# A hybrid delta-rule and GLA decoder trunk: decay sums, decay rows and key products at the head of the even step, and another order on GpSimd

### What is the reference?

```python
proj = x @ w_in                      # 1024 -> 3608 columns
dn_qkv = silu(causal_short_conv(concat(dn_q, dn_k, dn_v), conv_w))
q = l2norm(cq) * DN_DK ** -0.5       # 4 heads of 128
k = l2norm(ck)
beta = sigmoid(dn_b)
g = -exp(dn_a_log) * softplus(dn_a + dn_dt_bias)
# chunked gated delta rule
decay = exp(G_i - G_j) where i >= j, G = cumsum(g)
lower = eye + strict(k_beta k^T * decay)
u, w = triangular_solve(lower, [v * beta, k_beta * exp(G)])
v_new = u - w @ S
o = (q * exp(G)) @ S + (q k^T * decay) @ v_new
S = S * exp(g_last) + k_dec^T @ v_new
o_dn = head_rms_norm(o) * silu(dn_z)
# gated linear attention, per-channel decay from a low-rank gate
log_f = log_sigmoid(g_r @ gate_w2 + gate_b) / 16
o_gla = head_rms_norm(gla(gq, gk, gv, log_f)) * silu(g_z)
x = layer_norm(ALPHA * x + concat(o_dn, o_gla) @ w_out)
```

### What does the change do?

The cumulative sums of g move from bank TB to bank RA and, with the decay rows and the cross products of the keys (KK), to the head of the even step on TensorE, with the first projection of the queries between rows and products; z_of, the second projection and s_and_o2 now follow them. VectorE reads the sums in a function of its own at the end of the odd step, and makes V ahead of o1_scale and state; ScalarE makes the exponentials of the decay rows ahead of zb. On GpSimd the squares of the queries move from the odd step into the even one, in two halves, one after the first joins of the solver and one after its last copy; the two norm scales and the two halo copies move from ahead of the solver to places inside it, and join is cut into two functions with the second norm scale between the two parts of join 4.

```diff
@@ -67,7 +67,7 @@
     if it % 2 == 0:
         a = (("PJ0", pre1), ("PJ1", pre1), ("Z", tok), ("CV0", pre1), ("PJ2", pre1), ("CV1", pre1),
              ("PJ3", pre1), ("VG", tok), ("XT", turn), ("ZG", tok))
-        tb = (("CUM", pre1), ("KHT", main), ("OGT", main))
+        tb = (("KHT", main), ("OGT", main))
         i0 = (("PP", pre1), ("KK", pre1))
         i1 = (("PP", pre1), ("KK", pre1))
     else:
@@ -77,7 +77,7 @@
         tb = (("KTR", pre2), ("QSUM", pre2), ("KHT", main), ("KSUM", keys), ("OGT", main), ("VTR", pre2))
         i0 = (("QK", pre2), ("L16P", pre2), ("L16Y", pre2), ("L32P", pre2), ("L64P", pre2), ("W", pre2))
         i1 = (("QK", pre2), ("L16Y", pre2), ("L32Y", pre2), ("L64Y", pre2), ("W", pre2))
-    ra = (("ZM", main), ("O2", main), ("GA", main))
+    ra = (("CUM", pre1), ("ZM", main), ("O2", main), ("GA", main))
     ro = (("O1", main), ("GO", main))
     return {"a": a, "tb": tb, "i0": i0, "i1": i1, "ra": ra, "ro": ro}
 
@@ -480,6 +480,11 @@
             def q_ap(tile, width, offset, dims):
                 return bass.AP(tile[:].tensor, offset, [[width, 64]] + dims)
 
+            def squares_q(it, half):
+                e.wait_ge(*a_read("CV%d" % half, it))
+                q = qT[:, (it // 2 + 1) % 2, 2 * half:2 * half + 2]
+                tt(sqs[:, 2 * half:2 * half + 2], q, q, ALU.mult).then_inc(S["sqq_ready"], 1)
+
             steps = [0]
 
             def stepped(ins):
@@ -512,7 +517,7 @@
                 stepped(tt(q_ap(Wq, 256, 2, [[68, 4], [16, 2], [1, 2]]), q_ap(s1, 512, 0, [[4, 4], [2, 2], [1, 2]]),
                            q_ap(s1, 512, 16, [[4, 4], [2, 2], [1, 2]]), ALU.add))
 
-            def join(s):
+            def join_first(s):
 
                 n, d = 8 // s, 2 * s * 17
                 for g in range(n):
@@ -521,6 +526,10 @@
                              q_ap(Wq, 256, 17 * s + g * d, [[0, s], [1, s], [16, s]]), ALU.mult)
                 stepped(ins)
                 pair_sums(s, n * s * s, Pq[:, 0:n * s * s], [[1, n * s * s]])
+
+            def join_second(s):
+
+                n, d = 8 // s, 2 * s * 17
                 for g in range(n):
                     ins = tt(q_ap(s1, 512, g * s * s * s, [[s * s, s], [s, s], [1, s]]),
                              q_ap(Wq, 256, g * d, [[16, s], [0, s], [1, s]]),
@@ -541,17 +550,15 @@
                         halo_out("PJ0", it)
                         halo_out("PJ1", it)
                     row_scale(c - 1)
-                    if main:
-                        norm_scale_D(c)
-                    if main:
-                        norm_scale_G(c)
-                    if stages(it + 1)[4]:
-                        halo_in("PJ0", it + 1)
-                        halo_in("PJ1", it + 1)
                     if pre1:
                         e.wait_ge(S["vq_in"], 16 * (b + 1))
                         stepped(e.tensor_copy(out=Wq[:, 1:240:34], in_=Vq[:, 1:240:34]))
                         join_pairs()
+                        e.wait_ge(*filled("tb", "KSUM", it - 1))
+                        squares_q(it, 0)
+                    if main:
+                        norm_scale_D(c)
+                    if pre1:
                         if it == -2:
                             load_w(0, Z_)
                             load_w(0, V_)
@@ -564,9 +571,18 @@
                         if it == 14:
                             e.wait_ge(*a_filled("Z", 14))
                             load_w(1, Z_)
-                        join(4)
-                        join(8)
+                        join_first(4)
+                    if main:
+                        norm_scale_G(c)
+                    if stages(it + 1)[4]:
+                        halo_in("PJ0", it + 1)
+                        halo_in("PJ1", it + 1)
+                    if pre1:
+                        join_second(4)
+                        join_first(8)
+                        join_second(8)
                         e.tensor_copy(out=Xq[:], in_=q_ap(Wq, 256, 0, [[1, 16], [16, 16]])).then_inc(S["sol_ready"], 1)
+                        squares_q(it, 1)
                 else:
                     b, k = (it + 1) // 2, (it + 3) // 2
                     if keys:
@@ -578,10 +594,6 @@
                         ins.then_inc(S["vmask_ready"], 1)
                     if keys:
                         halo_out("PJ1", it)
-                    if pre2:
-                        e.wait_ge(*a_read("CV1", it - 1))
-                        e.wait_ge(*filled("tb", "KSUM", it - 2))
-                        tt(sqs[:], qT[:, b % 2], qT[:, b % 2], ALU.mult).then_inc(S["sqq_ready"], 1)
                     if pre2:
                         halo_in("PJ2", it)
                         halo_in("PJ3", it)
@@ -895,26 +907,24 @@
                     if main:
                         o1(c)
                     if pre1:
-                        pj(it, 0, b, Q_, 0)
-                        bank_free("tb", "CUM", it)
+                        bank_free("ra", "CUM", it)
                         e.wait_ge(S["g3_ready"], b + 1)
                         for j in range(3):
-                            mm(TB[:, 0:8], maskLE_bf[:], g3[:, j, :], start=(j == 0), stop=(j == 2))
+                            mm(RA[:, 0:8], maskLE_bf[:], g3[:, j, :], start=(j == 0), stop=(j == 2))
                         for j in range(3):
-                            ins = mm(TB[:, 8:16], ones_bf[:].broadcast_to([128, 128]), g3[:, j, :], start=(j == 0), stop=(j == 2))
-                        ins.then_inc(S["tb_filled"], 1)
-                    if pre1:
+                            ins = mm(RA[:, 8:16], ones_bf[:].broadcast_to([128, 128]), g3[:, j, :], start=(j == 0), stop=(j == 2))
+                        ins.then_inc(S["ra_filled"], 1)
                         decay_rows(it, 0)
                         decay_rows(it, 1)
-                    if main:
-                        z_of(c)
-                    if pre1:
-                        pj(it, 1, b, Q_, 256)
-                    if main:
-                        s_and_o2(c)
-                    if pre1:
+                        pj(it, 0, b, Q_, 0)
                         cross(it, 0, "KK", lambda h: kT[:, h, 0:128])
                         cross(it, 1, "KK", lambda h: kT[:, h, 128:256])
+                    if main:
+                        z_of(c)
+                    if pre1:
+                        pj(it, 1, b, Q_, 256)
+                    if main:
+                        s_and_o2(c)
                     if tok:
                         token_major("Z", it, Z_)
                     if pre1:
@@ -971,7 +981,7 @@
                         conv(it, 1)
                     if pre2:
                         bank_free("tb", "QSUM", it)
-                        e.wait_ge(S["sqq_ready"], b + 1)
+                        e.wait_ge(S["sqq_ready"], 2 * b + 2)
                         for j in range(8):
                             ins = mm(TB[:, j:j + 1], sqs[:, j % 4, (j // 4) * 128:(j // 4 + 1) * 128], ones_bf[:])
                         ins.then_inc(S["tb_filled"], 1)
@@ -1127,17 +1137,17 @@
                 if it % 2 == 0:
                     b = it // 2 + 1
                     if pre1:
-                        e.wait_ge(*emptied("tb", "CUM", it))
+                        e.wait_ge(*emptied("ra", "CUM", it))
                         act(E[:, b % 2, 0:24], ein[:], AF.Exp).then_inc(S["E_ready"], 1)
-                    if main:
-                        zb_of(c)
-                    if pre1:
                         for cc_ in range(2):
                             e.wait_ge(*filled("i%d" % cc_, "PP", it))
                             for h in range(4):
                                 ins = act(ET[:, cc_, h, :], I[cc_][:, h * 128:(h + 1) * 128], AF.Exp,
                                           bias=cc[:, 4 * cc_ + h:4 * cc_ + h + 1])
                             ins.then_inc(S["i%d_read" % cc_], 1)
+                    if main:
+                        zb_of(c)
+                    if pre1:
                         raw_evac("PJ1", it)
                     if tok:
                         evac("Z", it, zD[:, n % 2], h4(a_bank("Z", it)[:, :]), AF.Silu)
@@ -1348,6 +1358,15 @@
             def statistics(c):
                 e.wait_ge(S["bn_ready"], 2 * c + 2)
                 e.bn_aggr(out=mv[:], in_=bn[:]).then_inc(S["mv_ready"], 1)
+
+            def sums_of_g(it):
+                b = it // 2 + 1
+                e.wait_ge(*filled("ra", "CUM", it))
+                e.wait_ge(S["neglbr_ready"], b + 1)
+                stt(cc[:], RA[:, 0:8], -1.0, neglbr[:], ALU.mult, ALU.subtract).then_inc(S["cc_ready"], 1)
+                e.tensor_copy(out=ein[:, 0:16], in_=RA[:, 0:16])
+                e.wait_ge(S["cc_ready"], b + 1)
+                tt(ein[:, 16:24], RA[:, 8:16], cc[:], ALU.add).then_inc(S["ra_read"], 1)
 
             def conv_weights(l, kind, k):
                 tile = CONV_TILE[kind] + 2 * k
@@ -1392,20 +1411,13 @@
                 if it % 2 == 0:
```

(44 more changed lines are left out.)

### What did one profiled run look like?

One profiled execution on the slowest core, in us unless ns is written; L12 is line 12 of the kernel. 1 busy time (PEld: TensorE's weight loads), 2 busy tenths in 40 slices (PEclk: granted clock), 3 DMA queues, 4 the chain that ended last, 5 costly groups with the idle time before them and its releaser, 6 DMA issues.

```text
span 1225.8 us, 34405 instructions; the slowest of 8 cores (1209.3 to 1225.8 us)
## 1 busy us (share of the span) xinstructions
PE 999.5 (82%) x12145; PEld 732.8 (60%) x12240; DVE 600.5 (49%) x1211; ACT 547.0 (45%) x1475; POOL 507.4 (41%) x1031
## 2 busy tenths in 40 slices
PE   3757889898989899796786688989898989988772
PEld 2535667666666666564564466666666766766541
DVE  2402546465355546345274254555555554646554
ACT  2414454453535455263352343636364545445241
POOL 5450534435162635317237154361716262433511
PEclk9877999899899999798899798989999999989896
DMA  8698231313122221616516583122222212131210
GB/s 122 100 120 121 62 76 46 84 47 70 43 57 60 53 66 43 109 38 95 110 46 89 98 147 86 47 59 54 60 68 59 55 42 71 38 75 38 57 52 35
DMA packets 134596, 85.77 MB, mean 70 GB/s; under 512 B 86528, under 2 KB 121504, under 8 KB 134432
## 3 DMA queue, kind: packets, MB, share of 16 engines
q1 hardware_dynamic: 110896, 56.18, 17.7%
q0 software_dynamic: 23536, 27.38, 16.6%
HBM read 83.13 MB, written 27.80 MB: 90 GB/s over the span
## 4 chain that ended last, share of the span: by engine, by line
PE 38%; POOL 17%; issue 14%; DMA 13%; ACT 12%; DVE 3%; SPq 1%; POOLq 1%; ACTq 0%; DVEq 0%
PE A L646 22%; PE I L646 11%; POOL s L366 10%; DMA XY<-wd 5%; DMA w<-w_in 4%; DMA wd<-Xq 3%; ACT ET L1055 3%; ACT gA L1055 2%; ACT L1055 2%; ACT og L1055 2%; DVE xr L1255 1%; PE TB L646 1%; ACT oT L1055 1%; PE RO L646 1%; PE RA L646 1%
## 5 line engine op out<-in xcount | busy, mean ns | idle before, releaser
L646 PE MATMUL A<-xT,w 128*128 128x256 bf16 (+1 forms) x2176 | 290.7, 292 | 30.7 <-ACT zD L1055 12.2
L646 PEld LDWEIGHTS A<-xT,w 128*128 128x128 bf16 (+1 forms) x2176 | 216.5, 104 | 78.9 <-issue 37.5
L646 PE MATMUL A<-w,xT 128*128 128x512 bf16 x704 | 176.5, 394 | 37.4 <-DMA w<-w_in 30.9
L646 PEld LDWEIGHTS A<-w,xT 128*128 128x128 bf16 x768 | 72.6, 101 | 109.8 <-issue 44.8
L646 PE MATMUL A<-w,oT 128*128 128x512 bf16 x481 | 119.6, 392 | 17.6 <-DMA w<-w_out 6.5
L646 PE MATMUL A<-raw,dgw 128*128 128x256 f32 x768 | 121.8, 301 | 3.3 <-issue 1.5
L646 PEld LDWEIGHTS A<-raw,dgw 128*128 128x128 f32 x768 | 103.0, 193 | 13.3 <-issue 6.0
L366 POOL TENSOR_TENSOR rs<-vv,mhalf 128x4 f32<-128x4 f32 x64 | 95.9, 1498 | 9.5 <-POOL vv L366 0.4
L1494 DVE TENSOR_TENSOR_SCAN gB<-keep,gA 128x512 f32<-128x512 bf16 x16 | 19.7, 1229 | 153.6 <-ACT gA L1055 153.6
L646 PEld LDWEIGHTS A<-w,oT 128*128 128x128 bf16 x512 | 48.0, 100 | 70.0 <-issue 26.7
L366 POOL TENSOR_TENSOR g<-sp,nA 128x8 f32<-128x8 f32 (+1 forms) x32 | 5.8, 202 | 196.0 <-ACT sp L1055 196.0
(11 more groups left out here) (182 smaller groups left out, 2146.3 us busy)
## 6 DMA issues: line engine op xcount, KB each, us to landing
xr<-x SPq DMA_DIRECT2D x32, 512.0 KB, 5.1
w<-w_in POOLq DMA_DIRECT2D x14, 1024.0 KB, 14.3
xa<-x POOLq DMA_DIRECT2D x32, 256.0 KB, 3.9
vd<-V SPq DMA_DIRECT2D x32, 256.0 KB, 2.6
XY<-wd SPq DMA_DIRECT2D x32, 256.0 KB, 4.7
x<-xr SPq DMA_DIRECT2D x16, 512.0 KB, 3.0
y<-xr SPq DMA_DIRECT2D x16, 512.0 KB, 2.6
w<-w_out POOLq DMA_DIRECT2D x4, 1024.0 KB, 18.3
```

Of the source, the lines that this page charges most:

```text
L646: return e.matmul(out, lhsT=lhsT, rhs=rhs, start=start, stop=stop)
```

### How long did it take before?

| what | value |
| --- | --- |
| median of 3 runs | 1226.36 us (1221.99 to 1253.16) |
| profiled execution, own time | 1227.33 us |
| its span on the slowest core | 1225.8 us (cores 1209.3 to 1225.8) |
| PE busy | 999.5 us, 82% |
| PE weight loads | 732.8 us, 60% |
| DVE busy | 600.5 us, 49% |
| ACT busy | 547.0 us, 45% |
| POOL busy | 507.4 us, 41% |
| granted TensorE clock, slowest core | 0.921 of full speed |
| chain that ended last | PE 38%, POOL 17%, issue 14%, DMA 13%, ACT 12% |

### Faster or slower?

The kernel now needs 3.0% less time.

The changed kernel takes 1187.65 us, the median of 6 runs (1178.71 to 1240.56), beside 1224.17 us for the kernel before, measured again with it (6 runs, 1215.04 to 1253.16). The ratio is 0.9698, with a 95% interval of 0.9637 to 0.9759: 3.0% faster, or some 37 us. The highest run of each kernel fell in a state in which one die has a lower clock; the ratios leave such runs out, the medians don't.

A forecast was written before the change was run, and what follows sets the result against it. TensorE was taken to bound the kernel through waits in its fixed order, with the solver chain as rival limit. A net 0.5 to 1.5 us in some 16 pairs, 8 to 24 us, took 1226 to about 1208 us, range 1183 to 1228.

The forecast's parts named there:

- TensorE's wait for the query squares: TensorE ahead of the query sums: its largest wait, 46.5 us in 16 waits, 2.7 us in the pair read, should go.
- the decay exponentials: TensorE's wait for them, 9.4 us in all, should go, since the projection now stands behind the decay rows.
- the turn of the outputs: GLA scale ready near 862.7, not 859.5; turn slips from 861.60 to about 863.9, a new wait of some 3 us.
- what the new head gives: Head of the even step: a wait of 0.6 us a pair goes, and V comes 1.6 us sooner.
- head start: V 1.6 us sooner, Vq there at 854.0, not 855.6; 5.4 us put into the solver eats nearly all of it.
- 3.3 us of waits that go against 3 that come: TensorE, each pair: waits of 2.7 and 0.6 us go, a new one of some 3 us comes at the turn.
- the solution 0.7 us sooner: End of the solver on GpSimd: after the work put in, the solution comes about 0.7 us sooner.
- what the squares do: GpSimd's query squares, in two halves inside and right behind the solver, should end TensorE's 46.5 us wait.
- 0.5 to 1.5 us a pair: Net gain in each of some 16 pairs, 8 to 24 us in all, the stall mostly changing its place.
- The side bet on the clock: Upper part of the gain if the low clock behind the query-sum stall goes (one projection 3.3 instead of 1.9 us).

### Why the prediction had the direction right and the size wrong

The forecast was 1208 us, 18 us faster, in a range of 1183 to 1228. The kernel took 1187.65 us against 1224.17, about 37 us faster: inside the range, and twice the gain.

**The main cause** is the new head of the even step: the sums of g, the decay rows and the products of the keys come first on TensorE. With this alone, and GpSimd's order as it was, the kernel took 0.9766 of the time before (0.9736 to 0.9796), some 29 of the 37 us. GpSimd's new order alone (norm scales and query squares inside the solver) made it slower, 1.0124 (1.0070 to 1.0179). Behind the new head that order adds the rest, 0.9766 to 0.9698, which is hardly clear of the noise. It is made of two parts: the norm scales inside the solver gain 0.021, and the squares moved into the solver lose 0.014.

With GpSimd's new order in place, what counts in the head is the place of the products. With them alone put back, the changed kernel took 1.0004 (0.9967 to 1.0041): the whole gain was gone, while TensorE's wait for the query squares stayed at 1.0 us. GpSimd now takes the products up when they land, and its norm scales stand behind that. V, made from the products, starts 5.4 us into the step instead of 8.8, the solver 12.6 instead of 21.1, and the solution is copied at 30.8 instead of 33.4. What the place of the products is worth with the old order on GpSimd was not run.

**Right: which waits would go.** The forecast had TensorE's wait for the query squares (46.5 us in all) and for the decay exponentials (9.4 us) disappear. They fell to 1.0 and 1.3 us.

**Right: where the stall would turn up.** The forecast had the norm scales, now inside the solver, delay the turn of the outputs (TensorE's transposes of the scaled outputs) into a new wait of some 3 us a pair. That wait rose from 10.1 to 47.2 us, or 2.3 us a pair. That this is so near is partly luck: the turn came 1.1 us later in the step, not 2.3, and TensorE stood ready for it sooner than the forecast had it.

**Wrong: what the new head gives, the term of the sum that was too small.** The forecast put 0.6 us a pair for it as a wait that goes, and V 1.6 us sooner as a head start that the work put into the solver nearly eats. The head alone gained 29 us, 1.8 us in each of 16 pairs. Two things were missed in it.

The first is two short waits of TensorE. Only the one for the decay exponentials was counted. A wait of 7.3 us for the residual's bank and one of 7.0 us for vp went with it, 23.7 us in all before. In one even step of the kernel before they looked like this (start us, us; in brackets the idle time before, and what ended it):

```profile
839.91 1.91 PE L646 MATMUL A<-xT,w 128*128 128x256 bf16 x16 [0.52 <-DVE xr L1255]
...
842.00 0.22 PE L646 MATMUL TB<-g,maskLE_bf 128*128 128x8 bf16 x3 [0.19 <-DVE vp L1252]
...
847.56 0.38 PE L646 MATMUL I<-kT 128*128 128x128 bf16 x4 [0.54 <-ACT ET L1055]
```

With the head moved alone these three waits fell by 22 us, most of its 29. So for each pair the forecast set 3.3 us of waits that go against 3 that come. Measured were 2.8 us for the squares and 1.4 for the three short waits, 4.2 together, against 2.3 at the turn and, by the median of the cores, 0.2 more for the solver's result to come back from DRAM.

The second is the size of the head start. V came 3.4 us sooner in the step (8.8 to 5.4). With the products alone put back it came at 7.7 us: 2.3 us come from their place, and 1.1 from the rest of the head, the short waits among it. What was missed went mostly through the solver. The forecast had the turn 2.3 us later in the step and the solution 0.7 us sooner; measured were 1.1 later and 2.6 sooner. The chain passes on what it is given. One more operation of 1.2 us inside the solver made the kernel 1.5% of before slower, about 19 us in 16 pairs (10 to 28 by the intervals).

**Wrong: what the squares do.** The forecast credited the move of the squares into the solver with the end of TensorE's wait for them. With the squares alone put back behind the solver, that wait was 1.9 us in all, and the kernel took 0.9558 of before: 1.4% less than with the change. Once the solver starts and ends sooner, the squares are done in time behind it, and the half of them inside takes 1.04 us on a chain with little or no slack (the difference, 17 us, is 1.1 us a pair). Even in the kernel before, moving the norm scales alone into the solver brought the wait for the squares down to 1.0 us, with the squares where they were. The time was 0.9923 of before (0.9878 to 0.9968), and the wait at the turn had grown to 66.5 us. With the squares moved too it was slower, 1.0124, with 80.5 us at the turn. A wait of TensorE that goes in this way has changed its place.

**The account.** By the median of the eight cores, a regular pair of steps, one without large weight loads, fell from 67.6 to 64.8 us. Of this about 1.0 us was lost from the step's start to the turn, 3.6 won from the turn to TensorE's first join on the solution, and 0.4 behind it. The 2.9 us are two to nearly six times the 0.5 to 1.5 us a pair of the forecast. The pairs with large weight loads gained about as much, 2.7 us each, so the miss lies in the regular pair itself. The slowest cores alone show less, 67.1 to 65.4 us.

**The side bet on the clock.** The forecast had the upper part of its range come from the low clock behind the stall for the squares. The mean granted clock of the slowest core rose from 0.921 to 0.937 of full speed, and TensorE's busy time fell from 999.5 to 984.7 us for the same work. But with the head moved alone the clock was 0.924 and the busy time 998.5 us, and 29 of the 37 us were there: most of the gain came without it. How much of the rest it is, no run here separates. The clock doesn't decide by itself either, as GpSimd's order alone had a mean granted clock of 0.927 and was slower.

### What carries over to other kernels?

When several engines hold fixed orders, measure every event from the first instruction of the step, on the engine that sets it, before you take differences, and list every wait on the way, the short ones too: two waits of half a microsecond were 14 us here. Take such lengths from all cores; the slowest core of one trace can be the odd one. Ask of each part of a change whether it pays without the others: an earlier input is worth little to an engine that is not yet free for it (V 3.4 us sooner, the solver 1.4), and freeing the engine is worth little while the input is late (9 us for the norm scales alone). A wait that disappears isn't a gain by itself. Move work off the loop that has no slack even when that work was the last thing waited for, and look again afterwards at whether it still has to be moved at all.

### What did the hardware show?

A small operation of GpSimd takes double its time when it meets VectorE's normalisation of the residual. The power of 128x4 values (rs) took 1.01 us in 34 of the 64 cases before, and none of those began under one of VectorE's two operations on 128x1024 floats; the 30 that did took 1.83 to 2.09 us. After the change 24 began under one, 21 of them at 1.94 to 2.09 us, and the remaining 40 mostly took 1.01. (All of this is on the slowest core of each trace.) In an even step of the kernel before, the power began at 857.50 and took 2.05 us; on VectorE stood

```profile
857.40 1.28 DVE L1255 SCALAR_TENSOR_TENSOR xr<-xr,rstd,lnb 128x1024 f32<-128x1024 f32 x1
```

which ended at 858.68, and the power ended 0.87 us behind that. The new order carries this into the solver. One such meeting, after the change, on GpSimd and VectorE:

```profile
827.27 1.18 POOL L366 TENSOR_TENSOR vv<-ssq,qn 128x4 f32<-128x4 f32 x1
828.60 2.06 POOL L366 TENSOR_TENSOR rs<-vv,mhalf 128x4 f32<-128x4 f32 x1
```

```profile
826.58 1.81 DVE L1265 SCALAR_TENSOR_TENSOR xr<-xr,mv,lng 128x1024 f32<-128x1024 f32 x1
828.50 1.28 DVE L1265 SCALAR_TENSOR_TENSOR xr<-xr,rstd,lnb 128x1024 f32<-128x1024 f32 x1
```

The first GpSimd operation takes 0.20 us elsewhere, so this solver lost 2.0 us. VectorE can pay too: its first operation, which began with 0.73 us of GpSimd's squares of the queries still to go, took 1.81 instead of 1.28 us.

The Trainium skill, page "SBUF — State Buffer", section "Summary: rules for kernel authors", has a VectorE operation with two inputs in SBUF and a GpSimd operation that reads SBUF exclude each other, the second to be issued being blocked until the first is done. Where GpSimd comes second, the traces here agree: 2.06 against 1.01 us for the same operation. Where the power comes first, they don't. Here VectorE began 0.15 us behind it, on GpSimd and VectorE, and neither took longer than alone:

```profile
534.04 1.02 POOL L366 TENSOR_TENSOR rs<-vv,mhalf 128x4 f32<-128x4 f32 x1
```

```profile
534.19 1.28 DVE L1265 SCALAR_TENSOR_TENSOR xr<-xr,mv,lng 128x1024 f32<-128x1024 f32 x1
```
